# Rows of the projection slabs, of the tokens and of their norm weight dealt to the SBUF partitions sixteen apart

## What was changed

The source side of three loads is given another order. `"(b e) c -> e b c"` with e = 16 makes the row b*16 + e the one that goes to partition e*8 + b: partitions 0 to 7 get rows 0, 16, ..., 112, partitions 8 to 15 get rows 1, 17, ..., 113, and so on. This is done for the 69 slabs of `w_in`, for the tokens and for the first 16 columns of `vecs` (the norm weight of the tokens). The other slabs keep row p on partition p. Bytes, number of transfers, and all compute instructions stay as they are.

```diff
+WEAVE, WOVEN = 16, ("ckv", "krope", "q_rope", "q_nope", "pool", "gate_a", "gate_b")
...
-            sp.dma_start(vec[:, 0:KD], vecs[:, 0:KD]).then_inc(gain_in, 16)
+            sp.dma_start(vec[:, 0:KD], vecs[:, 0:KD].rearrange("(b e) c -> e b c", e=WEAVE)).then_inc(gain_in, 16)
             for g in range(NSLAB):
                 for i in range(4):
                     if g == X_AT[i]:
-                        sp.dma_start(xT[:, 4 * i:4 * i + 4, :], x_all[:, 4 * i:4 * i + 4, :]).then_inc(x_in[i], 16)
+                        sp.dma_start(xT[:, 4 * i:4 * i + 4, :],
+                                     x_all[:, 4 * i:4 * i + 4, :].rearrange("(b e) k t -> e b k t", e=WEAVE)
+                                     ).then_inc(x_in[i], 16)
...
                 n = slab_columns(g)
-                sp.dma_start(raw[slot_of(g)][:, 0:n], slabs[g, :, 0:n]).then_inc(raw_full[slot_of(g)], 16)
+                rows_ = slabs[g, :, 0:n]
+                if STREAM[g][0] in WOVEN:
+                    rows_ = rows_.rearrange("(b e) c -> e b c", e=WEAVE)
+                sp.dma_start(raw[slot_of(g)][:, 0:n], rows_).then_inc(raw_full[slot_of(g)], 16)
```

## The computation

```python
h = rmsnorm(x, norm_attn_g)
z = h @ w_in                      # queries | kv latent | rope key | pooling channels | 2 gates
q, c_kv, k_rope, u_pool, z_gate = split(z)
...                               # latent attention, causal pooling
merged = gates[:, :, 0] * (o_attn @ w_attn_out) + gates[:, :, 1] * (o_pool @ w_pool_out)
x = x + merged @ w_o
x = x + conv_ffn(rmsnorm(x, norm_ffn_g), w_up, conv_w, conv_b, w_down)
y = rmsnorm(x, norm_final_g)
```

## Baseline

| | before |
|---|---|
| time, median of 3 runs | 810.4 us (809.25 to 810.93) |
| the profiled execution: its own time | 809.45 us |
| the profiled execution: span of the slowest core (core 4) | 807.7 us |
| spans of the eight cores | 805.5 to 807.7 us |
| PE / DVE / ACT / POOL busy | 77% / 8% / 11% / 8% |
| moved by the 16 DMA engines of the core | 268.42 MB, mean 332 GB/s |
| mean granted TensorE clock, all cores | 0.980 to 0.990 |

### Profiler output for the unedited kernel

One profiled execution on the slowest core, in us unless ns is written; L12 is line 12 of the kernel. 1 busy time (PEld: TensorE's weight loads), 2 busy tenths in 40 slices (PEclk: granted clock), 3 DMA queues, 4 the chain that ended last, 5 costly groups with the idle time before them and its releaser, 6 DMA issues.

```text
span 807.7 us, 8390 instructions; the slowest of 8 cores (805.5 to 807.7 us)
## 1 busy us (share of the span) xinstructions
PE 619.2 (77%) x3395; PEld 278.0 (34%) x3395; DVE 67.1 (8%) x180; ACT 85.9 (11%) x178; POOL 66.0 (8%) x177
## 2 busy tenths in 40 slices
PE   4898988899999986766676876776767767656664
PEld 3464333334443352243322222222222224334332
DVE  2514100010110000000000000000000000000000
ACT  2001112022222110000110000000000000000000
POOL 4000100030000000000011101111101110000000
PEclk9999999999999999999999999999999999999999
DMA  8999999999999999999999999999999999999996
GB/s 260 337 321 340 342 338 338 347 330 338 338 335 342 318 343 347 338 344 336 334 344 340 345 334 334 343 344 339 338 342 338 341 341 339 339 333 337 343 341 171
DMA packets 40212, 268.42 MB, mean 332 GB/s; under 512 B 5859, under 2 KB 6957, under 8 KB 8301
## 3 DMA queue, kind: packets, MB, share of 16 engines
q1 hardware_dynamic: 39098, 265.30, 97.5%
q0 software_dynamic: 736, 2.36, 0.9%
q10 hardware_dynamic: 340, 0.22, 0.1%
HBM read 267.20 MB, written 0.65 MB: 332 GB/s over the span
## 4 chain that ended last, share of the span: by engine, by line
DMA 97%; PE 1%; SPq 1%; issue 1%; DVE 0%; ACT 0%; DVEq 0%
DMA raw<-in_slabs 97%; PE ps L920 1%; SPq L347 0%; SPq L360 0%; SPq L353 0%; SPq L349 0%; ACT z_cos L678 0%; SPq L343 0%; DVEq L168 0%; DVE x L911 0%; ACT token_sums L497 0%; DVE token_sums L708 0%; DVE token_sums L695 0%; DVE token_sums L714 0%; DVE token_sums L704 0%
## 5 line engine op out<-in xcount | busy, mean ns | idle before, releaser
L920 PE MATMUL ps<-raw,h 128*42 128x512 f32 x704 | 170.2, 602 | 78.3 <-DMA raw<-in_slabs 74.8
L920 PE MATMUL ps<-raw,h_own 128*42 128x512 f32 (+1 forms) x512 | 119.2, 598 | 7.7 <-DMA raw<-in_slabs 7.7
L920 PE MATMUL ps<-raw,hid 128*42 128x256 f32 x704 | 85.9, 387 | 46.9 <-DMA raw<-in_slabs 46.9
L920 PEld LDWEIGHTS ps<-raw,h 128*42 128x42 f32 x704 | 43.8, 118 | 186.0 <-issue 159.5
L920 PEld LDWEIGHTS ps<-raw,hid 128*42 128x42 f32 x704 | 49.9, 119 | 81.8 <-issue 64.0
L494 ACT ACTIVATE z_sb<-ps,rstd_rows 106x512 f32<-106x512 f32 (+1 forms) x38 | 26.1, 687 | 318.1 <-PE ps L920 318.1
L920 PEld LDWEIGHTS ps<-both_groups,z_sb 106*128 106x128 f32 (+1 forms) x352 | 42.7, 191 | 30.5 <-issue 30.4
L920 PEld LDWEIGHTS ps<-raw,h_own 128*42 128x42 f32 (+1 forms) x512 | 29.4, 119 | 68.7 <-issue 65.1
L920 PE MATMUL ps<-both_groups,z_sb 106*128 106x42 f32 (+1 forms) x352 | 47.5, 285 | 0.0
L920 PE MATMUL ps<-h,raw 128*128 128x264 f32 (+1 forms) x160 | 37.0, 418 | 10.4 <-DMA raw<-in_slabs 10.4
L920 PE MATMUL ps<-raw,merged 128*42 128x256 f32 x256 | 30.9, 381 | 16.5 <-DMA raw<-in_slabs 16.5
(11 more groups left out here) (195 smaller groups left out, 324.2 us busy)
## 6 DMA issues: line engine op xcount, KB each, us to landing
raw<-in_slabs SPq DMA_DIRECT2D x248, 1024.0 KB, 12.3
xT<-in_x_all SPq DMA_DIRECT2D x4, 528.0 KB, 12.3
raw<-in_slabs SPq DMA_DIRECT2D x4, 256.0 KB, 9.8
raw<-in_slabs SPq DMA_DIRECT2D x1, 512.0 KB, 11.4
cst<-in_consts SPq DMA_DIRECT2D x1, 418.0 KB, 16.4
x<-in_x_tok SPq DMA_DIRECT2D x2, 168.0 KB
out_y<-x ACTq DMA_DIRECT2D x2, 84.0 KB
out_y<-x SPq DMA_DIRECT2D x2, 84.0 KB
```

The costliest lines, as they stand in the source:

```text
L920: return nc.tensor.matmul(out, lhs, rhs, start=start, stop=stop, skip_group_check=True)
```

## A guess before measuring

The prediction took the stream of slabs, limited on the memory side, to bound the kernel. Its sum was 810.4 - 0 to 1 = 810.0 us, with a range from 800.0 to 823.0 us.

## Timing with the edit

The kernel now needs 11.4% more time.

| | before | after |
|---|---|---|
| time, median | 810.66 us (4 runs) | 904.35 us (896.06 to 908.61, 4 runs) |
| ratio after / before | | 1.1137, 95% interval 1.1074 to 1.1201 |
| the profiled execution: its own time | 809.45 us | 896.06 us |
| its span, slowest core | 807.7 us | 894.2 us |
| spans of the eight cores | 805.5 to 807.7 us | 863.9 to 894.2 us |

What follows compares the result with a forecast made beforehand.

Steps and rivals of the forecast that it cites:

- What bounds the kernel: Whole kernel: the stream of slabs sets the end; 97% of the last chain is slab loads, TensorE waits only 1.1 us.
- The part concerned: 68 slabs of 1 MiB, half a slab and the tokens: about 74 MB, 218 us at 339 GB/s; remaining 590 us unchanged.
- The failed step: Altered loads: sixteen engines share the same saturated memory in either order, a few tenths of a per cent at most.
- the first slab and tokens: Start of the kernel: they were expected to land as before.
- The way to the other side: Altered loads: engines meet in SBUF or rows in HBM; 5% over 218 us, 11 us, so 821 us; slower: chance 0.35.
- Its other half: Altered loads: engines read rows that meet in the same part of HBM; shares the 5% loss, 11 us.
- The cut of a gain by TensorE: From 180 to 300 us TensorE is almost always busy, so a stream arriving much earlier would fill the ring and wait.

## Afterwards

### Why the prediction was wrong

**The cause of the 94 us.** The 69 slabs of `w_in` came in at about 240 GB/s in place of 339 because their source was taken in 16 groups of 8 rows. Two runs show that it is the grouping. With the 16 groups kept and the old order of rows restored (an unused row of HBM behind every 8 keeps the groups apart), the kernel took 908.24 us (241 GB/s in these loads) beside 815.3 us before. With 64 groups of 2 rows in place of 16 of 8, and the rows still out of order, it took 818.08 us (337 to 338 GB/s) beside 818.31.

**Why the grouping costs this is argued, not shown.** The likely reason is that the 16 DMA engines then write other sets of SBUF partitions and get in one another's way there. With plain transfers that cover the lower and then the upper 64 partitions, the rate was 233 to 239 GB/s and the time 920.69 us; with transfers that cover the even and then the odd ones, the rate was 335 to 337 GB/s. The partitions written together differ between these two, and so do the rows read together. Against a cause in HBM speak two facts: the change and the run with the old order read their rows in quite different orders and both got about 240 GB/s, and 128 rows that lie 128 KiB apart were read at 334 GB/s. No run changed the partitions alone. That the halves and the 16 groups lose for the same reason is inferred from like numbers: an 8 KiB packet took 556 ns by median in the change, 574 with the 16 groups in the old order and 578 with the halves, but 309 before, with 64 groups, and with even and odd partitions (60 to 200 us, slowest core). A median of 1.8 times 309 ns and a 95th percentile of twice that would fit engines that meet in pairs. Which engine writes which partition no record of the traces shows, nor is it excluded that the form with 16 groups costs something by itself.

The Trainium skill suggests how the sets could come about. "DMA: Bandwidth & Descriptors", section "The descriptor swizzle", has each engine of a 128-partition transfer write two runs of four partitions, 32 apart, that lie on one port, for transfers issued as here too. "SBUF — State Buffer", section "Door 1: The DMA port swizzle", puts partitions 0 to 63 on one half of the 16 ports and 64 to 127 on the other, and counts only the ports that a transfer reaches; by its 436 GB/s for all ports an estimate for half of them is 218 GB/s. The rates of the halves, 233 to 239 GB/s, lie 7 to 10% above that, with up to four slabs under way, and the even and odd partitions, which by the page's map reach all ports, kept 335. Dealt as 16 groups of 8, an engine would get eight neighbouring partitions, which lie on two ports of the page's map, both shared with one other engine; that this is how they are dealt is inferred, not shown. If the 64 rows of the even or odd transfers were dealt in the same way, in neighbouring fours, their engines would share ports by the same map; they lost nothing, so they are dealt otherwise or this account lacks something.

**What bounds the kernel: right.** The prediction said that the stream of slabs sets the end. After, the chain that ended last is again 97% loads of slabs, and the SP queue, which issues them, waited 1.4 us for TensorE in all.

**The part concerned: right.** About 74 MB were said to be affected, 218 us at 339 GB/s, and the rest to keep its rate. Behind the slabs of `w_in` the rate is 341 GB/s, as before. The same 74 MB at 240 GB/s take 308 us, 90 us more. The span of the core with this rate grew by 86.5 us (807.7 to 894.2), and the time by 94 us by the medians.

**The failed step: "I expect the sixteen engines to share the same saturated memory in either order, a few tenths of a per cent at most".** This put the cost of the new form of load at next to nothing. One equal rate in all stretches showed that all those loads met one limit. It didn't show that another form of load would meet no lower one. Every load of slabs and tokens before was taken as 128 rows to 128 partitions, so the trace held no price for a source in 16 groups. In place of a few tenths of a per cent the rate lost 29% (240 of 339). A small part of the same step missed too: the first slab and tokens were to land as before, but TensorE's first product with them began at 12.6 us in place of 10.4.

**The way to the other side: named, but mis-sized.** The prediction named two engines that meet at the same part of SBUF as one way to a slower kernel, and put 5% of the rate on it, 11 us and 821 us; the loss was 29% and 94 us. The 5% came from no row. A bound could have been estimated: 339 GB/s over 16 engines is 21 GB/s each, while the shortest packets ran at 26.5 GB/s (8 KiB in 309 ns). If engines shared a path of that pace by twos, all sixteen would get 8 x 26.5 = 212 GB/s, and 74 MB would take 349 us, 131 us more. By this estimate that way could cost up to 131 us, and the range should have reached far above 823 us. Its other half, rows that meet in the same part of HBM, didn't show: with the rows of a slab 128 KiB apart the kernel took 819.34 us beside 815.3, and 334 GB/s in those loads beside 335 in the others.

**The cut of a gain by TensorE** was never put to the test, since there was no gain.

### What to carry to other kernels

A rearranged source can cost a load 29% of its rate, even where every row stays one long run of 8 KiB and the destination is unchanged; most likely it changes which SBUF partitions the DMA engines write together. Keep 128 rows (or, as here, 64 groups of 2) as the outer dimension, or give the order to the data in HBM, and look at the GB/s of the stretch. Where a trace has no load of the new form, bound its rate by the pace of one engine and by how many could share a path, and let the range reach that bound.

### What the runs showed of the hardware that was not expected

- Splitting a 1 MiB load into partitions 0 to 63 and 64 to 127 cost about 30% of the rate (233 to 239 GB/s, where the unaltered loads of that run had 338) with up to four slabs under way; splitting it into even and odd partitions cost nothing (335 to 337 GB/s).
- Having up to four slabs under way didn't bring the rate back: in the change it was 233 to 241 GB/s in the stretches of the altered slabs alone, still above the 212 GB/s estimated for engines that always share by twos.
- The eight cores, with the same program, lost unequally: 242 to 266 GB/s from 20 to 285 us in the change and 231 to 248 with the two halves, beside 336 to 339 before. No run shows why.
- Rows 128 KiB apart in HBM were read at 334 GB/s, beside 335 for contiguous slabs in the same run. Pieces of 4 KiB were read at 329 to 330 GB/s, beside 335 for 8 KiB in the same run.
- With even and odd partitions, a mean granted TensorE clock of 0.80, between its levels of 1.2 and 2.4 GHz, on core 3 from 100 to 200 us, with TensorE busy in all of it, was enough to make TensorE the bound: the SP queue waited for it to free a buffer, the rate fell to 270 GB/s in the next stretch, and the core took 831.5 us where core 0, at full clock there, took 811.9.
